# Reordering a software-pipelined expert loop: one third of the next expert's gate and up product moves ahead of the down product

**Trace summary.** The page is one execution under the profiler, slowest core; times in us unless marked ns, Lnnn a source line. Parts: engine busy times, 40 slices in busy tenths (PEclk is TensorE's granted clock), DMA queues, the critical chain, the costliest instruction groups (busy, mean ns, idle before and its releaser), DMA issues.

```text
span 1854.6 us, 36096 instructions
## 1 busy us (share of the span) xinstructions
PE 1598.2 (86%) x15137; PEld 1081.8 (58%) x15137; DVE 617.0 (33%) x1524; ACT 396.3 (21%) x973; POOL 110.5 (6%) x186
## 2 busy tenths in 40 slices
PE   4999888888888599999955999999989849898895
PEld 2435655565555466666633766766656646666674
DVE  3232155545521211111123666676651031111112
ACT  1111254445421111100112233333321011110001
POOL 0002002212210100000020000000000010000001
PEclk9999889989889599999977999999979959999997
DMA  9265248867582389999882244444422277999993
GB/s 305 99 240 194 86 135 260 268 207 239 184 331 102 116 286 387 371 388 378 331 247 68 71 131 131 131 137 126 159 76 69 90 263 267 388 372 379 378 356 104
DMA packets 235491, 410.53 MB, mean 221 GB/s; under 512 B 16680, under 2 KB 105481, under 8 KB 235273
## 3 DMA queue, kind: packets, MB, share of 16 engines
q1 hardware_dynamic: 195952, 331.11, 51.1%
q0 software_dynamic: 14848, 48.97, 7.9%
q10 hardware_dynamic: 24524, 28.07, 5.1%
HBM read 366.46 MB, written 41.65 MB: 220 GB/s over the span
## 4 chain that ended last, share of the span: by engine, by line
PE 68%; DVE 8%; issue 5%; DMA 4%; ACT 3%; POOL 1%; SPq 1%; ACTq 0%; DVEq 0%; POOLq 0%
PE bank L1359 18%; PE bank L1869 12%; PE bank L1379 9%; PE bank L2238 4%; PE bank L770 3%; PE bank L1061 3%; PE bank L1912 2%; PE bank L1923 2%; PE bank L810 2%; DMA arena<-in_state_ret 1%; PE bank L778 1%; PE bank L1345 1%; PE bank L242 1%; PE bank L1114 1%; PE bank L1939 1%
## 5 line engine op out<-in xcount | busy, mean ns | idle before, releaser
L1359 PE MATMUL bank<-ring,arena 128*32 128x256 f32 x6144 | 352.5, 386 | 36.9 <-issue 35.1
L1359 PEld LDWEIGHTS bank<-ring,arena 128*32 128x32 f32 x6144 | 238.9, 112 | 143.1 <-issue 55.9
L1869 PE MATMUL bank<-xnT,ring 128*128 128x320 f32 x768 | 228.3, 454 | 0.9 <-ACT catT L1812 0.9
L1869 PEld LDWEIGHTS bank<-xnT,ring 128*128 128x128 f32 x768 | 150.1, 200 | 65.5 <-issue 13.2
L1379 PE MATMUL bank<-ring,arena 128*32 128x256 f32 x3072 | 172.4, 380 | 5.3 <-issue 2.9
L1478 DVE TENSOR_TENSOR arena<-arena,bank 128x128 f32<-128x128 f32 x96 | 27.7, 289 | 387.0 <-ACT arena L1423 387.0
L1379 PEld LDWEIGHTS bank<-ring,arena 128*32 128x32 f32 x3072 | 116.7, 110 | 51.6 <-issue 10.4
L770 PE MATMUL bank<-ident,ring 128*128 128x128 f32 x512 | 91.1, 327 | 28.6 <-DVE ring L946 12.5
L1423 ACT ACTIVATE arena<-bank 128x128 f32<-128x128 f32 x96 | 26.7, 278 | 374.2 <-PE bank L1359 374.2
L286 PE MATMUL bank<-ring,xnT 128*128 128x512 f32 x224 | 99.5, 605 | 6.6 <-DVE xnT L251 6.6
L770 PEld LDWEIGHTS bank<-ident,ring 128*128 128x128 f32 x512 | 66.7, 164 | 49.1 <-DVE ring L946 18.1
(11 more groups left out here) (341 smaller groups left out, 1948.2 us busy)
## 6 DMA issues: line engine op xcount, KB each, us to landing
ring<-in_w_expert_down SPq DMA_DIRECT2D x32, 2048.0 KB, 13.3
ring<-in_w_expert_gate SPq DMA_DIRECT2D x32, 2048.0 KB, 13.2
ring<-in_w_expert_up SPq DMA_DIRECT2D x32, 2048.0 KB, 19.0
ring<-in_cache_k SPq DMA_DIRECT2D x128, 256.0 KB, 3.4
ring<-in_cache_v POOLq DMA_DIRECT2D x128, 256.0 KB, 4.3
ring<-in_w_in_even SPq DMA_DIRECT2D x9, 2048.0 KB, 12.8
ring<-in_w_in_odd SPq DMA_DIRECT2D x16, 1024.0 KB, 10.0
arena<-x_slots ACTq DMA_DIRECT2D x32, 384.0 KB, 6.9
```

The costliest lines, as they stand in the source:

```text
L1359: mm = pe.matmul(bank[2 + s][pair_rows(p), 0:256].rearrange("p (q n) -> p q n", q=2), x_in[par][:, k, 32 * s:32 * s + 32], w[:, :, k, P * ...
L1869: mm = pe.matmul(bank[c % 3][:, 0:NT], w[:, k, P * (c % 4):P * (c % 4) + P], xnT[:, k, 0:NT], start=(k == 0), stop=(k == KC - 1))
```

**Starting point.**

| | before |
|---|---|
| median of 3 runs | 1856.33 us (1853.65 to 1859.36) |
| profiled execution: its own time | 1856.33 us |
| profiled execution: span of the trace | 1854.6 us |
| PE (TensorE matmul) busy | 1598.2 us (86%) |
| PEld (TensorE weight load) busy | 1081.8 us (58%) |
| DVE (VectorE) busy | 617.0 us (33%) |
| ACT (ScalarE) busy | 396.3 us (21%) |
| POOL (GpSimd) busy | 110.5 us (6%) |
| L1359 (gate and up), PE busy, x6144 | 352.5 us |
| L1379 (down), PE busy, x3072 | 172.4 us |
| DMA, mean over the span | 221 GB/s, 410.53 MB |
| mean granted TensorE clock | 0.914 of full speed |

**Computes.**

```python
D_MODEL = 1024
MOE_GROUPS = 4
MOE_EXPERTS_PER_GROUP = 4      # 16 experts
MOE_TOPK = 2
EXPERT_FF = D_MODEL // 2       # 512
...
# for each token x (after rmsnorm): group = argmax of the group logits,
# then the two best experts e1, e2 of that group, with gates g1, g2
#   y = sum over i of g_i * (silu(x @ w_gate[e_i]) * (x @ w_up[e_i])) @ w_down[e_i]
#   h = h + y
```

**Change tried.** In the loops of the three engines, `turn_x(e + 1)` now stands ahead of `turn_hidden(e - 1)`, and the second third of gate and up of expert e (`gate_up(e, e % 2, 1)`, with `silu(e, 1)` and `hidden(e, 1)`) stands ahead of the down product of expert e-1 (and the copies that empty it) instead of behind it. No instruction is added or removed, and SyncE's program of loads is the same.

```diff
--- before.py
+++ after.py
@@ -1386,15 +1386,16 @@
             for e in range(N_EXPERTS + 1):
                 if e < N_EXPERTS:
                     gate_up(e, e % 2, 0)
+                if e + 1 < N_EXPERTS:
+                    turn_x(e + 1, 1 - e % 2)
                 if e:
                     turn_hidden(e - 1)
-                if e + 1 < N_EXPERTS:
-                    turn_x(e + 1, 1 - e % 2)
+                if e < N_EXPERTS:
+                    gate_up(e, e % 2, 1)
                 if e:
                     for s in range(ST):
                         down(e - 1, 1 - e % 2, s)
                 if e < N_EXPERTS:
-                    gate_up(e, e % 2, 1)
                     gate_up(e, e % 2, 2)
             for t, n in TILES:
                 pe.wait_ge(sem("gu_done"), UP * l + N_EXPERTS + t + 1)
@@ -1449,13 +1450,14 @@
                     take_x(e + 1)
                 if e + 3 < N_EXPERTS:
                     load_x(e + 3)
+                if e < N_EXPERTS:
+                    silu(e, 1)
                 if e:
                     for s in range(ST):
                         if (ST * (E + e - 1) + s) % 2 == 0:
                             take_y(e - 1, s)
                     store_y(e - 1)
                 if e < N_EXPERTS:
-                    silu(e, 1)
                     silu(e, 2)
             act.sem_inc(sem("gates_moved"), 33)
             act.sem_inc(sem("sil_done"), UP - ST * N_EXPERTS)
@@ -1496,16 +1498,17 @@
             for e in range(N_EXPERTS + 1):
                 if e < N_EXPERTS:
                     hidden(e, 0)
+                if e + 1 < N_EXPERTS:
+                    take_x(e + 1)
                 if e:
                     take_hidden(e - 1)
-                if e + 1 < N_EXPERTS:
-                    take_x(e + 1)
+                if e < N_EXPERTS:
+                    hidden(e, 1)
                 if e:
                     for s in range(ST):
                         if (ST * (E + e - 1) + s) % 2 == 1:
                             take_y(e - 1, s)
                 if e < N_EXPERTS:
-                    hidden(e, 1)
                     hidden(e, 2)
             def weigh(t, n):
                 dve.wait_ge(sem(f"hi_picked{t}"), 16 * l + 16)
```

**Estimate beforehand.** The prediction took the expert loop to be bound by weight transfers (DMA at 383 GB/s). 1856.3 - 1.4 (covered copy) - 1.0 (earlier gate and up) gave 1854 us, 8 times in 10 between 1846 and 1861.

**Effect.** Change in run time: +0.64%.

| | before | changed |
|---|---|---|
| median | 1854.5 us (1847.64 to 1865.05) | 1866.97 us (1859.38 to 1878.53) |
| ratio to before, 95% interval | | 1.0064 (1.0045 to 1.0084), some 12 us |
| profiled execution: its own time | 1856.33 us | 1858.65 us |
| profiled execution: span of the trace | 1854.6 us | 1856.9 us |
| PE busy | 1598.2 us | 1596.7 us |

The kernel got slower. The profiled execution of the changed kernel was shorter than each of its timed ones, so its trace shows less of the loss than the medians do: 2.3 us of some 12. What it shows is where the loss sits: from the first matmul of gate and up to the last of the down product, the two loops took 595.5 us before and 598.8 us changed.

A forecast was written before the change was run, and what follows sets the result against it.

The forecast's parts named there:

- what bounds the loop: Expert loop: TensorE's stops, 17.2 us in layer 0 and 18.0 us in layer 1, are waits for gate and up weights.
- the covered copy: Before the down product: the moved 3.45 us third covers the copy of the turned hidden rows, saving 1.4 us in all.
- The wait of 0.7 us in the turn of the last expert: Last expert's turn, no x left to turn: a 0.7 us stop in each layer, 1.4 us in all, taken off.
- so the engines don't run dry: Down load moves from 781.0 to about 784.5, up weights arrive until 789.67, so DMA engines stay busy at the transfers' rate.
- The sum: Whole kernel: 1856.3 - 1.4 - 1.0 = 1854 us; the 1.0 is gate and up landing 0.5 us earlier per layer.
- My strongest case for slower: Start of each layer: delayed load idles DMA engines 3.45 us, giving 1862 us; slower by over 0.3% had chance 0.11.

**Why the prediction was wrong.**

The change was forecast to leave the time as it was (1854 us, 1846 to 1861), and the kernel took 1866.97 us, 0.64% more.

**The main cause.** The loop lives on its weight loads. With a third of gate and up ahead of the down product, the place for down weights comes free 3.45 us later, and the output is stored later too. When TensorE has stopped for weights and the third behind the stop is slow (64 matmuls in 5.35 us instead of 3.66), the queue of loads now runs empty before the next down load is asked for. In the profiled execution of the changed kernel that happened in each of the seven turns with a slow third: 17.3 to 18.8 us passed there between the request for gate weights and that for the next down weights, and the DMA share fell from 1.04 to between 0.37 and 0.88 in a window of 2 us. In its other turns, of at most 16.7 us, the share stayed at 0.96 or more. DMA time lost in the two loops rose from 2.2 to 9.1 us. With the new order kept but the down weights asked for at the old time (a third place for them), the kernel took 0.9987 (0.9959 to 1.0014) of the time before: no loss. With TensorE's old order kept but the down load and the stores made late, it took 1.0041 (1.0016 to 1.0067): by the middle values, two thirds of the loss.

**Right: what bounds the loop.** I read the stops of TensorE, for which the trace named no releaser, as waits for weights behind full DMA engines (383 GB/s). The runs bear that out: with 24.5 us of useless transposes put ahead of these waits, the stops shrank from 40.2 to 22.1 us (and TensorE stood still 11.5 us ahead of the transposes), and the changed kernel became no slower, but faster (1.0000 of the time before, instead of 1.0064).

**Right, and small: the covered copy.** The wait of 0.7 us in the turn of the last expert went away, once in each layer. But I had judged the swap of the two turnings only together with the moved third. Made alone it uncovers the copy of the hidden rows in nearly every turn (0.8 us, 15 times in layer 0), and that kernel took 1.0033 (1.0007 to 1.0059).

**Wrong: "so the engines don't run dry".** This is the step that failed. I had moved the down load by 3.45 us within one normal turn, found up weights still arriving for 5 us more, and called the rest slack. A normal turn isn't the one that counts. In the turn before with a stop of 2.07 us and a slow third behind it, 13.9 us passed between asking for gate weights and asking for the next down weights; 3.45 us more make 17.35 us, and that is what the changed kernel shows in such a turn. The loads queued there lasted about 16 us only (882 to 898 us), and the DMA share fell to 0.37. The sum also took off 1.0 us for gate and up weights that would land earlier behind a later down load; no run shows that gain.

**Wrong: where a dry queue could come.** My strongest case for slower was one dip of 3.45 us at the start of each layer, 1862 us. The dips came in the middle of the loops, behind slow thirds, and not at the start: in layer 0 of the changed kernel the windows of 20 us from 660 to 700 us hold a share of at least 1.03.

**Overlooked: the slow third.** The 64 matmuls of the first third take 3.66 us, but 4.9 us to 5.35 us in some turns with a stop of over 2 us: 7 such thirds in the changed kernel's trace, 2 in that before. In the windows there the granted clock is at 0.50 for 2 us, which is 1.2 GHz of 2.4 GHz, after TensorE had stood still. The 1.3 to 1.7 us come on top of the stop and push the next down request back further. In that trace they decided it: the changed kernel's three stops of 3.18, 3.24 and 3.31 us whose thirds ran at full clock left the queue full, while stops of 2.23 to 2.48 us with a slow third emptied it. The Trainium skill, TensorE: Matmul & The Clock Gate, section "HAM oscillation — how this bites in real kernels", describes this pattern: a wait for DMA between bursts of matmuls lets the clock fall, so that the next burst starts slow. The trace agrees in part: in the traces of both kernels each slow third stands behind such a wait, of 2.07 us or more, but those three waits of over 3.1 us were followed by none.

**Only together.** Neither part makes the whole loss alone. The late down load with the old order took 1.0012 (0.9989 to 1.0035); its trace has the same emptied queue, but with four slow thirds and 3.6 us lost. Five slow thirds, but no late down load, are in the trace of the kernel with a third place for down weights, which lost nothing. The late down load and the whole new order, but with the stops filled, lost nothing either (1.0000), and one slow third was left. My first theory, that the late down load by itself costs the 12 us, fell with the first of these.

**Open.** The profiled execution shows 2.3 us of the 12 (3.2 us in the two loops). That the other executions lost their time in the same way is argued, not shown: their mean clock was 0.909, against 0.914 for the kernel before, so they spent more time at the lower clock, and the five slowest of the 21 had 0.902 to 0.909, the five fastest 0.908 to 0.913. Why the stops grew long with the change isn't settled. With the down load late and the old order, making the stores late as well took the kernel from 1.0012 to 1.0041 (1.0016 to 1.0067), but the intervals overlap, and no run made the stores alone late. Nor is it settled whether the new order adds something to the late transfers, as 1.0041 and 1.0064 (1.0045 to 1.0084) are no further apart than their intervals.

**What to carry to other kernels.**

In a loop that lives on its loads, count a reordering first by when it frees each buffer, and then compare the longest time between two requests, not the usual one, with what the queue holds. A stop and a stretch at the lower clock behind it add to that time (here up to 4.1 and 1.7 us), so a few us of slack in a normal turn can be none in a bad one. If work must go ahead of the last use of a buffer, give the load another place to go, as the third place for down weights did (0.9987 of the time before, instead of 1.0064).

**What was not expected of the hardware.**

Six useless transposes ahead of each wait for weights made the changed kernel faster (ratio to before 1.0000 against 1.0064). TensorE's stops of 2 to 4 us didn't all lead to a slow third: in the changed kernel's trace one of 4.13 us and one of 2.23 us did (4.92 and 5.35 us for 64 matmuls), but three of 3.18 to 3.31 us didn't (3.66 us).
